# Rank as the tie-break of a list scheduler, and a cost for scans

## What was changed

The scheduler computes for each operation its rank: its own estimated duration plus the largest rank of those that depend on it (a DMA counts as 2500 ns). On each engine it collects the candidates in the window, and takes the one with the highest rank among those whose start (with the penalty for a change of ScalarE's function table) is at most `slack` later than the earliest. `slack` is 0, so rank decides among equal starts. Between engines the earliest start still decides. A scan of n columns on VectorE is estimated at 100 + 2.2 n ns where it was 60 + 1.1 n. The window stays at 48. Two more settings come in, `a2_act` (1) and `conv_act` (0); with these values they choose the instructions that were there before.

```diff
+            if "scan" in getattr(fn, "__name__", ""):
+                return 100.0 + n * CFG["scan_cost"]
             return max(160.0, 60.0 + n * 1.1)
...
+        succ = [[] for _ in ops]
+        for o in ops:
+            for pi in o.preds:
+                succ[pi].append(o.idx)
+        rank = [0.0] * len(ops)
+        for o in reversed(ops):
+            m = 0.0
+            for si in succ[o.idx]:
+                if rank[si] > m:
+                    m = rank[si]
+            rank[o.idx] = m + (o.dur if o.eng != "sp" else 2500.0)
+        slack = CFG.get("slack", 0.0)
...
-                    key = (st + pen, o.idx)
-                    if best is None or key < best[0]:
-                        best = (key, e, o, st, pen)
+                    cands.append((st + pen, o, st, pen))
+                if not cands:
+                    continue
+                m = min(c[0] for c in cands)
+                pick = None
+                for c in cands:
+                    if c[0] <= m + slack:
+                        if pick is None or (rank[c[1].idx], -c[1].idx) > (rank[pick[1].idx], -pick[1].idx):
+                            pick = c
+                key = (pick[0], pick[1].idx)
+                if best is None or key < best[0]:
+                    best = (key, e, pick[1], pick[2], pick[3])
```

More of the change, by code:

```diff
@@ L10 @@
 AF = mybir.ActivationFunctionType
-CFG = {"score_banks": [4, 5], "n_et": 3, "n_pt": 4, "vbank": 3, "window": 48, "rope_add": "pool", "n_qk": 2}
+CFG = {"score_banks": [4, 5], "n_et": 3, "n_pt": 4, "vbank": 3, "window": 48, "rope_add": "pool", "n_qk": 2, "a2_act": 1, "conv_act": 0, "scan_cost": 2.2, "slack": 0.0}
 SEQ = 4096
@@ L61, in __init__, with _est @@
         self.last_tab = "none"
-    def _est(self, eng, args, kwargs):
+    def _est(self, eng, args, kwargs, fn=None):
         out = kwargs.get("out", args[0] if args else None)
@@ L85, in _add @@
         o.eng = eng; o.fn = fn; o.args = args; o.kwargs = kwargs; o.idx = len(self.ops)
-        o.dur = self._est(eng, args, kwargs)
+        o.dur = self._est(eng, args, kwargs, fn)
         o.tab = _act_tab(kwargs.get("func")) if eng == "act" else None
@@ L144, in flush @@
                 cnt = 0; i = p0
-                while i < len(lst) and cnt < self.WINDOW:
+                cands = []
+                while i < len(lst) and cnt < CFG["window"]:
                     o = lst[i]; i += 1
@@ L486, in conv @@
                         rk = list(skeys) + [kprm]
-                        S.op("dve", V.tensor_scalar, rk, [dkey], out=dst[:, lo:hi], in0=src[:, lo:hi], scalar1=prm[:, 1:2],
-                             scalar2=prm[:, 4:5], op0=ALU.mult, op1=ALU.add)
+                        if CFG["conv_act"] and n > CTX:
+                            S.op("act", A.activation, rk, [dkey], out=dst[:, lo:hi], in_=src[:, lo:hi], func=AF.Identity, scale=prm[:, 1:2], bias=prm[:, 4:5])
+                        else:
+                            S.op("dve", V.tensor_scalar, rk, [dkey], out=dst[:, lo:hi], in0=src[:, lo:hi], scalar1=prm[:, 1:2],
+                                 scalar2=prm[:, 4:5], op0=ALU.mult, op1=ALU.add)
                         l0 = max(lo, 1)
@@ L523, in gates @@
                                  scale=clt[:, 2 * d + 1:2 * d + 2], bias=clt[:, 2 * d + 1:2 * d + 2])
-                            if s_ % 2 == 0:
+                            if s_ % 2 < CFG["a2_act"]:
                                 S.op("act", A.activation, [("tr", i), ("cl", p, d)], [bkey], out=bbuf[:, sl], in_=tr[:, 0:w_], func=AF.Exp,
```

## What the kernel has to compute

```python
q, k, v, z_a, u, z_l = split(h @ w)
attn = neighbourhood_attention(rope(qn), qn, rope(kn), v, kcn, vch, rpb)  # 8 x 16 window + context keys
uc = depthwise_conv(u, conv_w, conv_b)
# RG-LRU, forward and backward: h_t = a_t * h_{t-1} + b_t
a = exp(-8 * r * softplus(-lam)); b = sqrt(1 - a * a) * (i * uc)
y = scan_forward(a, b) + scan_backward(a, b)
x = x + gate * (concat([attn * silu(z_a), y * silu(z_l)]) @ w_out)
```

## Where the time went without the edit

| | before |
|---|---|
| time, median of 3 | 1704.06 us |
| the profiled execution's own time | 1705.72 us |
| its span on the slowest core | 1704.4 us |
| TensorE matmul busy | 1064.4 us (62%) |
| ScalarE busy | 948.8 us (56%) |
| VectorE busy | 887.1 us (52%) |
| GpSimd busy | 91.0 us (5%) |
| share of the chain that ended last: TensorE, VectorE, ScalarE, issue | 40%, 24%, 15%, 13% |

### Profiler output for the unedited kernel

One profiled execution on the slowest core, in us unless ns is written; L12 is line 12 of the kernel. 1 busy time (PEld: TensorE's weight loads), 2 busy tenths in 40 slices (PEclk: granted clock), 3 DMA queues, 4 the chain that ended last, 5 costly groups with the idle time before them and its releaser, 6 DMA issues.

```text
span 1704.4 us, 22768 instructions; the slowest of 8 cores (1689.8 to 1704.4 us)
## 1 busy us (share of the span) xinstructions
PE 1064.4 (62%) x5608; PEld 462.2 (27%) x5608; DVE 887.1 (52%) x1718; ACT 948.8 (56%) x1730; POOL 91.0 (5%) x72
## 2 busy tenths in 40 slices
PE   5822277437146121478778787787777877774599
PEld 1221132102012000133333333333333433331244
DVE  0253354784883977245554455635556355551233
ACT  1436448866766676266665666666666556662000
POOL 0000000000000000111110101101001011000000
PEclk9955598659558555687776978778887878865799
DMA  9764310010000000401112001211002011005888
GB/s 279 217 197 136 115 41 0 1 54 3 12 13 1 25 0 12 133 26 32 32 48 62 29 29 32 61 48 41 20 30 65 19 41 32 20 4 160 293 295 294
DMA packets 72203, 125.86 MB, mean 74 GB/s; under 512 B 5510, under 2 KB 44553, under 8 KB 72074
## 3 DMA queue, kind: packets, MB, share of 16 engines
q1 hardware_dynamic: 72076, 124.42, 23.1%
HBM read 97.13 MB, written 27.26 MB: 73 GB/s over the span
## 4 chain that ended last, share of the span: by engine, by line
PE 40%; DVE 24%; ACT 15%; issue 13%; DMA 5%; SPq 2%; DVEq 1%; ACTq 0%
PE ps L211 31%; PE psx L211 7%; DVE T L211 6%; DVE ptb L211 3%; DVE BC L211 3%; DVE BB L211 3%; ACT rtb L211 2%; ACT etb L211 2%; SPq L208 2%; ACT rdb L211 2%; ACT L211 2%; DVE rdb L211 2%; DMA wm<-w_mod 1%; DVE r2b L211 1%; DVE qpl L211 1%
## 5 line engine op out<-in xcount | busy, mean ns | idle before, releaser
L211 PE MATMUL ps<-hT,wbf 128*128 128x512 bf16 x1280 | 368.9, 419 | 83.5 <-DVE wbf L211 49.6
L211 DVE TENSOR_TENSOR ptb<-etb,Fint 128x512 bf16<-128x512 bf16 (+4 forms) x560 | 165.8, 316 | 87.7 <-PE psx L211 35.3
L211 ACT ACTIVATE etb<-ps 128x192 bf16<-128x192 f32 (+2 forms) x368 | 171.3, 499 | 58.1 <-DVE ptb L211 38.2
L211 PEld LDWEIGHTS ps<-hT,wbf 128*128 128x128 bf16 x1280 | 128.1, 105 | 240.9 <-issue 143.0
L211 PE MATMUL ps<-ucbf,gw 128*128 128x512 bf16 x128 | 66.1, 538 | 193.1 <-ACT ucbf L211 94.6
L211 PE MATMUL psx<-ptb,vaug 128*128 128x256 bf16 (+1 forms) x736 | 153.6, 311 | 36.6 <-DVE ptb L211 32.4
L211 PE MATMUL ps<-qrot,krot 64*128 64x256 bf16 (+1 forms) x736 | 141.8, 300 | 14.6 <-ACT ptb L211 8.3
L211 PE MATMUL ps<-wo,hT 128*128 128x512 bf16 x512 | 116.1, 391 | 37.1 <-DVE ot L211 20.3
L211 ACT ACT_TABLE_LOAD x63 | 80.8, 1283 | 57.3 <-DMA r1b<-rpbG 14.6
L211 DVE TENSOR_TENSOR rdb<-rdb,sza 64x256 f32<-64x256 f32 x128 | 53.7, 419 | 103.9 <-ACT rdb L211 103.2
L211 ACT ACTIVATE ptb<-ps 128x512 bf16<-128x512 f32 x128 | 76.7, 599 | 54.3 <-PE ps L211 46.3
(11 more groups left out here) (99 smaller groups left out, 1666.1 us busy)
## 6 DMA issues: line engine op xcount, KB each, us to landing
xt<-x SPq DMA_DIRECT2D x32, 512.0 KB, 4.9
xo<-x SPq DMA_DIRECT2D x32, 512.0 KB, 6.4
out<-ot SPq DMA_DIRECT2D x32, 512.0 KB, 4.4
wm<-w_mod SPq DMA_DIRECT2D x16, 768.0 KB, 9.6
wst<-w_in SPq DMA_DIRECT2D x24, 512.0 KB, 4.0
cst<-cosT SPq DMA_DIRECT2D x32, 256.0 KB, 2.6
snt<-sinT SPq DMA_DIRECT2D x32, 256.0 KB, 3.0
hT<-mixD SPq DMA_DIRECT2D x8, 1024.0 KB, 12.8
```

The costliest lines, as they stand in the source:

```text
L211: ins = o.fn(*o.args, **o.kwargs)
```

## On the chip

The edit saved 5.9% of the run time.

The changed kernel takes 1606.49 us, the median of ten runs (1598.08 to 1623.77), against 1703.91 us of the kernel before in ten runs beside it. The ratio is 0.9412, with a 95% interval of 0.9379 to 0.9445: 5.9% faster, far beyond the 0.8% of the forecast and outside its range.

What follows compares the result with a forecast made beforehand. The prediction saw no engine full in the recurrence, its time going into a chain alternating between ScalarE and VectorE. It summed 1704 - 8 (sums) - 6 (square-root waits) = 1690 us, range 1655 to 1716 us.

Steps and rivals of the forecast that it cites:

- Nothing in the attention: Attention stage: TensorE busy 155.33 of 200 us at clock 0.80, program order already nearly follows the chain; no gain counted.
- Setup unchanged: Setup stage, before the recurrence: taken as unchanged, as was the output stage; no gain counted.
- Recurrence, 14 us forecast: Recurrence stage: 8 us from sums leaving the chain, 6 us from shorter waits of the products for the square root.
- sums of the two directions: Recurrence, second direction: rank puts next quarter's product and scan ahead of sum and gating; half of 15.8 us, 8 us, leaves chain.
- the products' wait for the square root: Recurrence: products wait 23.7 us for ScalarE's square root; truthful scan times and chain-first ties recover about a quarter, 6 us.
- More truthful scan times help: Recurrence: scans planned at 1.19 us take 2.35 us; truthful times, with chain-first ties, cut the square-root wait by 6 us.
- The 37 us that were missing from the plan: Recurrence: VectorE time the old scan estimate left out, about 1.16 x 32 = 37 us over forward and backward scans.
- The three gaps at the projections of the next block stay: Recurrence: three long gaps stay, because 136 matmuls still stand before the second direction in a window of 48.
- The way to slower: Attention: low-rank projections hide attention matmuls or leave none for gaps; 24 us lost against 10 gained, about 1718 us; slower 0.28.
- The side: Whole kernel: faster rather than slower, with chances 0.55 faster, 0.17 within 0.3%, 0.28 slower.

## Review

### Why the forecast had the side right and the size wrong

The forecast was 1690 us (1655 to 1716), faster with a chance of 0.55; measured were 1606.5 us.

- **The main cause** is the new order among equal starts on the engines beside TensorE. With rank on ScalarE, VectorE, GpSimd and the DMA queue, and TensorE left in recorded order, the kernel took 1610.2 us, 0.9454 of the time before (0.9429 to 0.9479); the full change has 0.9412 (0.9379 to 0.9445). Half of the gain lies in the attention, 865 to 812 us, and that run has all of it (811.8 us): there TensorE idled 183 us in place of 212, and the same matmuls took 628 us in place of 654, at a granted clock of 0.825 in place of 0.79.
- **"Nothing in the attention", because recorded order already nearly follows the chain: this step failed.** It is the largest miss, 53 us. TensorE's busy share of 155 of 200 us was read as a sign that little could be moved, while waits that end behind the two other engines were in the profile: on core 2 TensorE idled 227 us in the stage, 85 of them behind the two Exps of the scores, and VectorE 104 us behind the softmax denominator. After the change they are 127, 31 and 23 us.
- **Which operations of the attention: spread, and not resolved.** Rank on ScalarE alone made the attention 942 us long, on VectorE alone 882 us, against 865 before, so neither engine alone brings the gain. Putting the normalisation of the softmax last, the most visible wait, brought 12 us. GpSimd and the DMA queue were not separated from ScalarE and VectorE in this stage.
- **"Setup unchanged": failed, 24 us.** Eight modulations of 0.546 us stood in a block ahead of reciprocals of 0.15 us for which ScalarE waited. Rank on VectorE alone gives 20 us there (198 to 178) and cuts that wait from 36.6 to 22.1 us. Rank on TensorE alone gives 16 us with such blocks still in place, so the effects of single engines don't add, and the block is a part of the cause. The DMA queue's ties alone gave 2.5 us, about the spread of unchanged setups.
- **Recurrence, 14 us forecast, 27 measured: right in part, undersized.** The forecast took 8 us of sums of the two directions off the chain; the sums' part of the chain fell from 18 to 8 us. It took 6 us off the products' wait for the square root; that wait fell from 28.9 to 18.5 us. What it left out are the convolutions of the next block: with the forward scans they went from 97 to 24 us of the chain, of which issue and matmuls gave most back, and ScalarE's wait for them fell from 44 to 13 us. VectorE's ties alone give 16 of the 27 us. The full change without TensorE's ties has 465 us and with them 454.
- **"More truthful scan times help": failed.** With the old estimate of 1.19 us for a scan that takes 2.35 us, and rank kept, the kernel took 1598.4 us, 0.9382 of before, and the recurrence 451 us. The 37 us that were missing from the plan changed no time. The scan cost without rank was not run.
- **"The three gaps at the projections of the next block stay": right.** On core 2 VectorE stands idle there for 11, 16 and 16 us before and for 24, 21 and 22 us after. They grew; the recurrence gained in spite of them.
- **The way to slower was there, but not as described.** The forecast feared that low-rank projections hide attention matmuls or leave none to fill the gaps; it reckoned with a stage of 790 us, which measured 865, and set 10 us of gain against the loss where its own terms are 14. With the value projections last among equal starts, without rank, the attention became 18 us longer (the kernel 1.0103 of before). But TensorE's idle time fell there, from 212 to 163 us; what grew was its busy time, 654 to 720 us, most of it the projections themselves, which as single matmuls were busy 128 us in place of 74. In the full change TensorE's ties cost the attention nothing and bring it nothing: 812.3 us with them, 811.8 without.
- **The side** was right by the stage it was forecast for, but 79 of the 106 us by which the stages became shorter lie in stages that the forecast took as unchanged. That the ties there would fall out well is not something it had reasons for: on single engines they made the attention both longer and shorter.

What stays open is the part of TensorE's clock. In five orders that leave TensorE's own ties as recorded (before; rank on ScalarE, on VectorE, on all but TensorE; the normalisation last) the busy time of the same matmuls in the attention goes from 628 to 750 us and the clock from 0.825 to 0.70, and their product stays between 516 and 527 us. So a lower clock is paid in busy time. With rank on ScalarE alone this is all of the stage's 77 us: TensorE is busy 96 us longer and idle 19 us less. But why one order gets a lower clock than another is not shown, and no run changes the clock alone. With useless matmuls added in the order of before the clock rose to 0.86 and the attention to 923 us, with 232 us of added work on TensorE.

### What to carry to other kernels

In a kernel whose orders are planned ahead and held by semaphores, look stage by stage in the trace for short operations of one engine that stand right ahead of what another waits for; here another choice among equal starts was worth 97 us although no engine was busier than 62%. Try a priority on all engines together and not only on the one with the visible wait: on ScalarE alone the same rule cost 4%, on VectorE alone it gained 0.8%, on TensorE alone 2.6%, on all engines 5.9%. And test the parts apart, since the part with the plainest reason, the scan estimate, gave nothing.

### What the runs showed of the hardware

TensorE's clock has two levels, and in the attention it goes back and forth between them every few microseconds. Windows of 2 us of the kernel before, core 7 (the first busy column is TensorE's, the third number from the end the granted clock):

```profile
1022.00:1024.00 2.00, 0.52 (x8) 0.33 (x6) 1.54 (x4) 0.69 (x2) 0.00 (x0) 1.00 0.02 8
1024.00:1026.00 2.00, 1.58 (x20) 1.12 (x18) 0.25 (x1) 1.58 (x3) 1.26 (x1) 1.00 0.18 61
1026.00:1028.00 2.00, 1.22 (x5) 0.39 (x5) 1.74 (x3) 1.33 (x4) 0.00 (x0) 0.64 0.00 0
1028.00:1030.00 2.00, 1.18 (x5) 0.27 (x4) 1.90 (x5) 0.66 (x2) 1.26 (x1) 0.50 0.69 200
...
1034.00:1036.00 2.00, 2.00 (x12) 0.88 (x11) 0.58 (x3) 1.00 (x2) 0.00 (x0) 0.50 0.00 0
1036.00:1038.00 2.00, 1.96 (x11) 0.82 (x9) 0.85 (x2) 1.46 (x5) 0.00 (x0) 0.80 0.00 0
1038.00:1040.00 2.00, 1.56 (x10) 0.69 (x11) 1.31 (x5) 1.95 (x5) 0.00 (x0) 1.00 0.00 0
```

In these rows the clock falls to 0.50 (1.2 GHz) during the third of three windows in which TensorE was busy 0.52, 1.58 and 1.22 us, and it is back at 1.00 (2.4 GHz) after TensorE had been busy nearly without a break. The Trainium skill says of this, in "TensorE: Matmul & The Clock Gate", Part 1, that "the default state is throttled, and activity releases the throttle"; the added matmuls, which raised the attention's mean clock from 0.70 to 0.835 and from 0.79 to 0.86, agree. They did not pay: the stage became 10 and 58 us longer.

Not expected: less idle time does not mean a higher clock. With the value projections last among equal starts TensorE idled 163 us in place of 212 in the attention, and the mean clock fell from 0.79 to 0.76; with rank on ScalarE alone it idled 193 us and the clock fell to 0.70. So the sum of the gaps does not decide; what does, no run here isolates. And ScalarE loaded its function tables more often with rank: in the recurrence of core 2 65 times in place of 52, 13 x 1.283 = 17 us more work, while the stage became 22 us shorter on that core.
